# A router's choice by ranks from all-pairs comparisons, in a two-layer kernel with a mixture of experts

## The diff under test

The group and both experts are chosen by ranks: each logit is compared with all others of its row, once for larger and once for equal; the equals count only where the other stands earlier, and the sum is the rank. Rank 0 and rank 1 are the choice. Both tiles' places come from two products of 64 columns in place of three of 32; a block of zeros ahead of the choice makes the second one fit. The maxima, the second logit, and the differences that the weights need are formed behind the choice, and the first two takes of gathered tokens stand ahead of the weights. One constant is cut from 128 columns to 16, and two tables are added.

```diff
--- before.py
+++ after.py
@@ constants @@
-CONST_WIDTHS = [("ident", 128), ("ones", 128), ("iota", 128), ...
+CONST_WIDTHS = [("ident", 128), ("ones", 128), ("iota", 16), ...
-                ("chunk0", 256), ("cos2", 64), ("sin2", 64), ("rev4", 4), ("rev8", 8),
+                ("chunk0", 256), ("cos2", 64), ("sin2", 64), ("lower4", 16), ("lower8", 64),
...
-    put("rev4", 4.0 - np.arange(4)[None, :])
-    put("rev8", 8.0 - np.arange(8)[None, :])
+    for n in (4, 8):
+        put(f"lower{n}", np.tri(n, n, -1).reshape(1, n * n))
@@ buffers @@
+        wexp, none_and_chosen, place = tile3(2, 32), tile3(96), tile3(2, 36)
+        aexp = none_and_chosen[:, 32:96].rearrange("p (i n) -> p i n", i=2)
...
@@ tensor_of_experts @@
-            pe.wait_ge(chosen, 1)
+            pe.wait_ge(chosen, 3)
             up, ones = C("upper"), C("ones")
-            pe.matmul(banks[5][:, 0:32], up, aexp[:, 0, :], start=True, stop=True)
-            pe.matmul(banks[5][:, 32:64], up, aexp[:, 1, :], start=True, stop=False)
-            pe.matmul(banks[5][:, 32:64], ones, aexp[:, 0, :], start=False, stop=True).then_inc(places_full, 1)
+            pe.matmul(banks[5][:, 0:64], up, none_and_chosen[:, 32:96], start=True, stop=False)
+            pe.matmul(banks[5][:, 0:64], ones, none_and_chosen[:, 0:64], start=False, stop=True).then_inc(places_full, 1)
@@ vector_of_experts @@
+            dve.memset(none_and_chosen[:, 0:32], 0.0).then_inc(chosen, 1)
...
-            def first_largest(onehot, x, largest, rev, n, tmp):
-
-                step(dve.tensor_tensor(tmp, x, b2(largest, n), ALU.is_equal))
-                step(dve.tensor_tensor(tmp, tmp, bc(rev.unsqueeze(1), [P, 2, n]), ALU.mult))
-                step(dve.tensor_reduce(top, tmp, AX.X, ALU.max))
-                step(dve.tensor_tensor(onehot, tmp, b2(top, n), ALU.is_equal))
+            def ranks(out, x, n, lower, beats):
+
+                larger, equal = beats[:, :, :, 0], beats[:, :, :, 1]
+                other, own = bc(x.unsqueeze(2), [P, 2, n, n]), bc(x.unsqueeze(3), [P, 2, n, n])
+                mark(dve.tensor_tensor(equal, other, own, ALU.is_equal), dve3)
+                link(dve, dve.tensor_tensor(larger, other, own, ALU.is_gt), dve3)
+                first = bc(lower.rearrange("p (e f) -> p e f", e=n).unsqueeze(1), [P, 2, n, n])
+                step(dve.tensor_tensor(equal, equal, first, ALU.mult))
+                step(dve.tensor_reduce(out, beats.rearrange("p i e v f -> p i e (v f)"), AX.X, ALU.add))
...
-            step(dve.tensor_reduce(gmax, lgg, AX.X, ALU.max))
-            first_largest(goh, lgg, gmax, C("rev4"), 4, gtmp)
+            ranks(grank, lgg, 4, C("lower4"), gbeaten)
+            step(dve.tensor_scalar(goh, grank, 0.0, None, ALU.is_equal))
             step(dve.tensor_tensor(prodg, lge, of_group, ALU.mult))
             step(dve.tensor_reduce(eg, prodg.rearrange("p i g e -> p i e g"), AX.X, ALU.add))
-            step(dve.tensor_reduce(m1, eg, AX.X, ALU.max))
-            first_largest(oh1, eg, m1, C("rev8"), 8, t8)
-            step(dve.scalar_tensor_tensor(out=eg2, in0=oh1, scalar=NEG, in1=eg, op0=ALU.mult, op1=ALU.add))
-            step(dve.tensor_reduce(m2nd, eg2, AX.X, ALU.max))
-            first_largest(oh2, eg2, m2nd, C("rev8"), 8, t8)
-            step(dve.tensor_tensor(s8, oh1, oh2, ALU.add))
-            dve.tensor_tensor(by_group(aexp), bc(s8.unsqueeze(2), [P, 2, 4, 8]), of_group, ALU.mult).then_inc(chosen, 1)
-            dve.tensor_tensor(gexp, lgg, b2(gmax, 4), ALU.subtract).then_inc(exp_in3, 1)
-            dve.tensor_tensor(ediff, m2nd, m1, ALU.subtract).then_inc(exp_in3, 1)
-            dve.wait_ge(chosen, 1)
+            ranks(rank, eg, 8, C("lower8"), beaten)
+            for i in range(2):
+                dve.scalar_tensor_tensor(out=by_group(aexp)[:, i], in0=bc(rank[:, i].unsqueeze(1), [P, 4, 8]), scalar=2.0,
+                                         in1=of_group[:, i], op0=ALU.is_lt, op1=ALU.mult).then_inc(chosen, 1)
+
+            mark(dve.tensor_reduce(gmax, lgg, AX.X, ALU.max), dve3)
+            mark(dve.tensor_reduce(m1, eg, AX.X, ALU.max), dve3)
+            mark(dve.tensor_scalar(oh1, rank, 0.0, None, ALU.is_equal), dve3)
+            step(dve.tensor_scalar(oh2, rank, 1.0, None, ALU.is_equal))
             dve.wait_ge(places_full, 1)
...
             dve.tensor_copy(first_place, counted).then_inc(shifted, 1)
+            dve.tensor_tensor(gexp, lgg, b2(gmax, 4), ALU.subtract).then_inc(exp_in3, 1)
+            step(dve.tensor_tensor(t8, eg, oh2, ALU.mult))
+            step(dve.tensor_reduce(m2nd, t8, AX.X, ALU.add))
+            dve.tensor_tensor(ediff, m2nd, m1, ALU.subtract).then_inc(exp_in3, 1)
+            for n in range(2):
+                dve.wait_ge(gather_full, n + 1)
+                take(2 * n, 2, banks[2 + 2 * n], xg_low)
             dve.wait_ge(exp_out3, 1)
             step(dve.tensor_reduce(gsum, gexp, AX.X, ALU.add))
...
             step(dve.tensor_tensor(p1, p1, gw, ALU.mult))
-            for n in range(2):
-                dve.wait_ge(gather_full, n + 1)
-                take(2 * n, 2, banks[2 + 2 * n], xg_low)
```

More of the change, by code:

```diff
@@ L30 @@
 HALF_PI = math.pi / 2
-CONST_WIDTHS = [("ident", 128), ("ones", 128), ("iota", 128), ("inv_freq", 8), ("halfpi", 1), ("eps", 1),
+CONST_WIDTHS = [("ident", 128), ("ones", 128), ("iota", 16), ("inv_freq", 8), ("halfpi", 1), ("eps", 1),
                 ("folds", 3), ("columns", 16), ("ssm_par", 96), ("norm_mix", 8),
                 ("none", 128), ("causal", 128), ("mask0", 512), ("mask1", 512), ("tri64", 64), ("slots", 32), ("upper", 128),
-                ("chunk0", 256), ("cos2", 64), ("sin2", 64), ("rev4", 4), ("rev8", 8),
+                ("chunk0", 256), ("cos2", 64), ("sin2", 64), ("lower4", 16), ("lower8", 64),
                 ]
@@ L70, in constants @@
     put("upper", (p <= np.arange(P)[None, :]) - PLACE0 * np.eye(P))
-    put("iota", np.arange(P)[None, :])
+    put("iota", np.arange(16)[None, :])
     put("chunk0", (np.arange(256) % 64 != 0)[None, :])
@@ L980, in scale_rows @@
                 dve.wait_ge(hT_ready, KD)
-            it = bc(C("iota")[:, 0:16].unsqueeze(1), [P, 32, 16])
+            it = bc(C("iota").unsqueeze(1), [P, 32, 16])
             ang16 = rs_ang = setup_tmp[:, 0:2, :].rearrange("p t n -> p (t n)")
@@ L1353, in tile3 @@
             return ap
-        gmax, gsum, gw, gtop = tile3(2), tile3(2), tile3(2), tile3(2)
-        gexp, goh, gtmp = tile3(2, 4), tile3(2, 4), tile3(2, 4)
-        prodg_, eg, eg2 = tile3(64), tile3(2, 8), tile3(2, 8)
+        gmax, gsum, gw = tile3(2), tile3(2), tile3(2)
+        gexp, goh, grank = tile3(2, 4), tile3(2, 4), tile3(2, 4)
+        gbeaten_, beaten_ = tile3(64), tile3(256)
+        gbeaten = gbeaten_.rearrange("p (i e v f) -> p i e v f", i=2, e=4, v=2)
+        beaten = beaten_.rearrange("p (i e v f) -> p i e v f", i=2, e=8, v=2)
+        prodg_, eg, rank = tile3(64), tile3(2, 8), tile3(2, 8)
         prodg = prodg_.rearrange("p (i g e) -> p i g e", i=2, g=4)
-        m1, m2nd, top, ediff, p1, p2 = (tile3(2) for _ in range(6))
-        oh1, oh2, t8, w8, s8 = (tile3(2, 8) for _ in range(5))
-        wexp, aexp, place = tile3(2, 32), tile3(2, 32), tile3(2, 36)
+        m1, m2nd, ediff, p1, p2 = (tile3(2) for _ in range(5))
+        oh1, oh2, t8, w8 = (tile3(2, 8) for _ in range(4))
+        wexp, none_and_chosen, place = tile3(2, 32), tile3(96), tile3(2, 36)
+        aexp = none_and_chosen[:, 32:96].rearrange("p (i n) -> p i n", i=2)
         cmax, cnum, warm = tile3(1), tile3(1), tile3(1)
```

## The computation

```python
g_logits = (xt @ w_rg) + b_rg
g_sel = jnp.argmax(g_logits, axis=-1)
g_w = jnp.max(jax.nn.softmax(g_logits, axis=-1), axis=-1, keepdims=True)
e_logits = ((xt @ w_re) + b_re).reshape(T, N_GROUPS, EXPERTS_PER_GROUP)
e_in_group = jnp.sum(e_logits * jax.nn.one_hot(g_sel, N_GROUPS)[:, :, None], axis=1)
top_v, top_i = lax.top_k(e_in_group, TOP_K)          # TOP_K = 2
e_w = jax.nn.softmax(top_v, axis=-1) * g_w
...
hid = jax.nn.silu(xb @ w1[e]) * (xb @ w3[e])         # tokens gathered by expert
return (hid @ w2[e]) * w[:, None]
```

## Baseline

| what | us |
|---|---|
| median of 3 runs | 1101.56 |
| the profiled execution's own time | 1103.28 |
| its span in the trace | 1101.5 |
| TensorE busy, VectorE busy | 957.5, 407.6 |
| last router product ends, about | 660.6 |
| first gather starts | 666.85 |
| DMA moved 0 GB/s | 673 to 675 |
| load issued next | 674.10 |
| DMA at 428 GB/s on average | from 690 |
| chain that ended last: DMA of expert weights | 32% of the span |

### Profiler output for the unedited kernel

One profiled execution on the slowest core, in us unless ns is written; L12 is line 12 of the kernel. 1 busy time (PEld: TensorE's weight loads), 2 busy tenths in 40 slices (PEclk: granted clock), 3 DMA queues, 4 the chain that ended last, 5 costly groups with the idle time before them and its releaser, 6 DMA issues.

```text
span 1101.5 us, 11971 instructions
## 1 busy us (share of the span) xinstructions
PE 957.5 (87%) x4724; PEld 486.1 (44%) x4724; DVE 407.6 (37%) x701; ACT 261.6 (24%) x637; POOL 157.3 (14%) x107
## 2 busy tenths in 40 slices
PE   8999999999999999999999999976666757677757
PEld 6644444448886448445444454423121313131312
DVE  6789889745521203273523213210110102020201
ACT  3585976424411021311312121000000000000000
POOL 0976687810000000000000000000000000000000
PEclk9999999999999999999999999988787988886987
DMA  9444234442224437544224778999999999999997
GB/s 355 188 152 153 89 141 153 147 144 114 104 89 155 153 140 282 201 152 154 76 77 153 313 323 336 429 426 425 427 428 425 430 428 429 428 425 430 427 428 306
DMA packets 29774, 292.88 MB, mean 266 GB/s; under 512 B 8480, under 2 KB 9376, under 8 KB 10912
## 3 DMA queue, kind: packets, MB, share of 16 engines
q1 hardware_dynamic: 28640, 292.21, 65.5%
q10 hardware_dynamic: 1088, 0.05, 0.1%
HBM read 291.20 MB, written 1.05 MB: 265 GB/s over the span
## 4 chain that ended last, share of the span: by engine, by line
PE 60%; DMA 32%; ACT 3%; DVE 2%; issue 2%; POOL 1%; SPq 0%; DVEq 0%; ACTq 0%; POOLq 0%
DMA mem<-in_experts 32%; PE psum L311 15%; PE psum L316 12%; PE psum L330 8%; PE psum L323 8%; PE psum L1540 3%; PE psum L782 3%; PE psum L1567 1%; PE psum L1868 1%; PE psum L1520 1%; PE psum L1557 1%; PE psum L816 1%; PE psum L876 1%; PE psum L864 1%; PE psum L803 1%
## 5 line engine op out<-in xcount | busy, mean ns | idle before, releaser
L1540 PE MATMUL psum<-mem 128*32 128x512 f32 x1012 | 149.4, 721 | 81.2 <-DMA mem<-in_experts 81.2
L323 PE MATMUL psum<-mem,hT 128*128 128x512 f32 x288 | 126.3, 595 | 0.9 <-ACT mem L621 0.9
L311 PE MATMUL psum<-mem,hT 128*128 128x512 f32 x288 | 125.5, 593 | 0.0
L1540 PEld LDWEIGHTS psum<-mem 128*32 128x32 f32 x1012 | 31.3, 121 | 179.8 <-DMA mem<-in_experts 111.5
L323 PEld LDWEIGHTS psum<-mem,hT 128*128 128x128 f32 x288 | 55.7, 196 | 65.2 <-issue 65.2
L311 PEld LDWEIGHTS psum<-mem,hT 128*128 128x128 f32 x288 | 54.2, 190 | 65.9 <-issue 65.7
L316 PE MATMUL psum<-mem 128*128 128x512 f32 x160 | 69.9, 593 | 0.6 <-ACT mem L1819 0.6
L1685 DVE SCALAR_TENSOR_TENSOR mem<-mem,psum 128x512 f32<-128x512 f32 x8 | 5.5, 689 | 161.7 <-ACT mem L1437 161.7
L316 PE MATMUL psum<-mem,hT 128*128 128x512 f32 x128 | 58.8, 602 | 3.8 <-ACT mem L1819 3.8
L1567 PE MATMUL psum<-mem 128*32 128x512 f32 x256 | 42.1, 793 | 20.6 <-DMA mem<-in_experts 16.5
L330 PE MATMUL psum<-hT,mem 128*128 128x256 f32 x256 | 57.6, 382 | 0.0
(11 more groups left out here) (365 smaller groups left out, 1211.9 us busy)
## 6 DMA issues: line engine op xcount, KB each, us to landing
mem<-in_experts SPq DMA_DIRECT2D x86, 2048.0 KB, 35.7
mem<-in_front SPq DMA_DIRECT2D x39, 2048.0 KB, 7.7
mem<-in_experts SPq DMA_DIRECT2D x18, 1024.0 KB, 33.9
mem<-in_front SPq DMA_DIRECT2D x2, 1024.0 KB, 10.5
xn<-in_xT SPq DMA_DIRECT2D x1, 1024.0 KB, 7.3
mem<-in_ssm_b SPq DMA_DIRECT2D x2, 512.0 KB, 12.7
mem<-in_ssm_c SPq DMA_DIRECT2D x2, 512.0 KB, 18.0
xres<-in_x SPq DMA_DIRECT2D x1, 1024.0 KB, 9.0
```

The costliest lines, as they stand in the source:

```text
L311: ins = pe.matmul(dst, lhs[:, k, P * i:P * i + P], w[:, k, c0:c0 + 512], start=(k == 0), stop=(k == nk - 1))
L323: ins = pe.matmul(dst, tokens[:, k, i], w[:, k, :], start=(k == 0), stop=(k == KD - 1))
L1540: ins = pe.matmul(banks[m // 2 % 2][32 * q:32 * q + 32, :], xgT[:, k, 32 * q:32 * q + 32], w[q][:, FF * kk:FF * kk + FF], start=(k == 0), ...
```

## On the chip

New time over old: 0.9983, so close to no change.

| | before | after |
|---|---|---|
| median, 17 runs each, us | 1101.56 | 1099.98 |
| ratio | | 0.9983 (95% interval 0.9976 to 0.9990) |
| the profiled execution's own time, us | 1103.28 | 1099.73 |
| its span, us | 1101.5 | 1097.9 |
| first gather starts, us | 666.85 | 665.26 |

The ratio is 1.9 us of 1101.56, between 1.1 and 2.6; the medians alone lie 1.6 us apart. One of the changed kernel's 17 runs took 1415.15 us at a mean granted clock of 0.67; the median counts it, the ratio does not. The two profiled executions lie further apart than that, 3.6 us of span: one pair of traces is not the mean of many runs.

A forecast was written before the change was run, and what follows sets the result against it. The kernel was taken to wait for the router here, with a DMA-bound rest behind. Chain and places (1.2 us) plus clock (1.6), together 2.8, cut to 2.5 by a load, gave 1099.2 us, range 1098.2 to 1101.2.

The forecast's parts named there:

- The chain: VectorE's dependent steps up to the choice: 20 in 4.3 us become ten linked, wider ones of 3.3 us, saving 1.0 us.
- The places: TensorE's products between choice and selection: two with two passes each in place of three save another 0.2 us.
- Nothing is lost behind: Behind the gather, DMA stands still at 673 to 675 us, so an earlier gather moves the DMA-bound rest by nearly as much.
- The clock: TensorE's 1.20 us idle ahead of the places puts its gather at 1.2 GHz; nearly closing that gap gives back 1.6 us.
- The load as a floor: First expert product waits for a load taking 7.2 us, so starts no earlier than 667.85; total cut from 2.8 to 2.5 us.
- The weights behind the choice: Steps moved behind the choice hide behind the products and the gather; no size of their own was given.

## Looking back

### Why the prediction was right, and which of its terms was not

The forecast was 1099.2 us, 2.4 us faster; measured are 1099.98 us and a ratio of 0.9983, 1.9 us faster (1.1 to 2.6). The main cause is a shorter path from the logits to the gather: the choice reaches TensorE 3.52 us behind VectorE's second step on the logits (the mark, from here on) in place of 4.61, and the places take 0.77 us in place of 0.96. That is 1.28 us, the same within 0.02 us in all three traces of the new choice at its normal length against those of the old one, and it reaches the end.

No run shows by itself where the other 0.6 us (1.9 less 1.28) come from. Three things can have a part in them: what TensorE's clock gives back in a part of the executions; a wait for a load, which takes some of that away; and a smaller first load, by which the whole stage may start up to 0.6 us earlier. The forecast counted the first too high and gave the third no term, so that its total came out near is in part luck. It had also held a gain of over 0.2% slightly more likely (0.50) than one within 0.2% (0.46); 0.17% was measured.

- **The chain.** The forecast counted 20 linked steps of 0.22 us against ten wider ones of 3.3 us together, 1.0 us less. The trace has 3.23 us from the first step of the choice to TensorE's start, against 4.32: 1.09 us less. With the short gap behind each, the wide steps took 0.31 to 0.33 us for 128 results and 0.46 us for the sum over 256 elements, where 0.33 and 0.5 had been set. The Trainium skill, page "VectorE: DVE Perf Modes", section "The TRN2 errata — SBUF-src ops pay a fixed extra latency per instruction", says that each operation of VectorE on SBUF pays a fixed cost beside what its elements take. These rows agree: 0.17 us for 8 results, 0.19 for 32, 0.28 for 128. That is why half the steps with up to 16 times the elements were a gain.
- **The places.** Two products of 64 columns in place of three of 32 were to save 0.2 us. Put into the kernel before by themselves they took 0.77 us in place of 0.96, so 0.19; the time, 0.9994 (0.9985 to 1.0003), is too coarse to show it.
- **Nothing is lost behind.** The forecast passed the whole shift on to the end, since DMA stands still until the first units are used. With the chain made longer the first expert product started 5.3 us later and the kernel took 5.5 us more (some 1.7 either way). In eleven traces, of the changed kernel, of the kernel before and of variants of both, the next load of expert weights was issued between 670.87 and 676.86 us, and the span ended 425.4 to 427.4 us after that issue in all of them: 426.2 on average with the old choice and with the new one. So this step held, for a delay and for a gain, and nothing else of the change has a price that shows behind that load. Little more can be had this way: DMA stood still from 673 to 675 us before, while after the change it is still busy for 0.33 of the microsecond from 671 and at work again in the next.
- **The clock: the term that was mis-sized.** The forecast read from one trace that the idle stretch of 1.2 us ahead of the places brings the gather to 1.2 GHz, and counted its 1.6 us, cut to 1.3 by the load, as gained in every execution. The same kernel traced again had the fast gather (2.02 us) once and the slow one (3.61 us) once. Over five traces with the old chain and that stretch, two of them with one small part changed, the clock fell in the gather in three. Where the stretch was 0.34 us or shorter the gather was always fast, in five traces; in two of these the clock had fallen earlier and was back before the gather. Three of five against none of five would come out so by luck once in twelve times. Closing the stretch alone, by two more warm-up products, gained 0.3 us (1.3 faster to 0.7 slower) in place of 1.5. So the slow gather is real and costs 1.6 us, but that the idle stretch brings it on is likely and not shown, and the mean gain is only a share of what one trace shows. Three in five of 1.6 us would be 1.0. The times don't settle the share: the kernel before with two more warm-up products puts it at one fifth (0.3 of 1.6 us), the one without any at three quarters (it was 1.2 us slower, where its slow gather accounts for 0.8 against a slow one and 2.4 against a fast one), each with bounds more than half wide.
- **The load as a floor.** The forecast had the first expert product wait for a load that lands 7.2 us after its issue. It did: 0.59 us, in the trace of the changed kernel. With another load moved behind it, it landed after 5.4 us and the wait was gone. In two other traces with the order of loads unchanged it landed after 5.9 and 6.4 us, and there was no wait, so this floor too is there in some executions only.
- **The weights behind the choice.** The forecast gave their move no time of its own. By itself it left the choice at 4.61 us and the gather at 6.14 us behind the mark.
- **The start, a term that the forecast doesn't have.** One constant was cut from 128 columns to 16, and the kernel's first load shrank from 258.5 to 202.5 KB. It lands 3.4 to 3.7 us after its issue in four traces, in place of 3.7 to 4.0 in seven, and the mark comes at 660.40 us on average in place of 660.96. No run changes this load alone, and on one chip the mark stood at 660.36 us with the old table and at 660.35 to 660.44 with the new one, so what it is worth stays open.

The parts can be added in more than one way: 1.28 us for chain and places and about 1.0 for the clock by three in five, less up to 0.6 for the load, are 1.7 to 2.3 us; an earlier start would add up to 0.6, and a smaller share of the clock would take as much away. All of this lies about the measured 1.9 (1.1 to 2.6). The sum is worked out from traces; beyond the 1.28 us no run tells its parts from each other.

By the Trainium skill, page "TensorE: Matmul & The Clock Gate", section "Part 1: The HAM clock gate (the "warmup" mystery)", TensorE's gate has two levels, set by how busy the engine has been of late, and where it changes over differs from run to run of one kernel. The traces agree with both: levels of 0.50 and 1.00 only, apart from the windows in which it changes, and 2.02 or 3.61 us for one gather of one program. By that rule the clock's term would have been counted as a share.

### What to carry to other kernels

Where tiny dependent steps follow each other, count steps before elements: comparing all pairs at once halves the chain and costs little. An effect of TensorE's clock that one trace shows may be absent from the next execution of the same program, so take a second and third trace before it is put into a sum as certain, and check the sum against many untraced runs. When a path gets shorter, look for the loads that were issued just in time for the old one. And when all times are taken from a mark inside the kernel, look also at whether the change moved the mark.

### What the runs showed of the hardware

- Warm-up products are the ones whose result nobody reads; they only keep TensorE busy ahead of the choice. The clock fell to 0.50 between 659 and 660 us with TensorE busy throughout, in products of 36 columns; two of five kernels with nearly no idle stretch had this (the changed one with five and with 19 warm-up products in place of eight). It cost next to nothing with five, since it was mostly warm-up products that ran slowly. With 19 they held the places back by 0.8 us (VectorE was done at 669.13, the places started at 669.98).
- Eight warm-up products are worth 1.2 us (0.2 to 2.2) to the kernel before: without them the clock is at 0.50 in the places and the whole gather, and the gather starts 2.17 us behind the places (665.53 to 667.70), in place of 1.53.
- The clock can fall soon after TensorE stops: without warm-up products it did so about 0.35 us after the last router product, and stayed at 0.50 for some 10 us, until the expert products ran.
- One load of 1 MB, issued at the same point of the same program, landed after 6.3, 7.2 and 7.5 us in three executions of the kernel before.
- The start of VectorE's second step on the logits varied by 0.9 us between three traces of the unchanged kernel (660.62, 660.71 and 661.51 us), and the variation was there in the first 13 us already. The stage was therefore measured from that step.
